# Issuing the inner-block moves from ScalarE instead of SyncE in a two-layer encoder trunk

## The diff under test

The transfers of the turned inner block (`move_blocks`) are taken out of SyncE's program and put into ScalarE's, in two lots of eight with one `split` between them. Their place there is fixed by counts of halves: after four copies behind the seven products. On ScalarE and VectorE, `op_inner` stands two halves earlier in `pair_head`, and one or two halves earlier behind the last pair. The point at which SyncE loads the next layer's memory tokens (`MEM_UNIT`) is two units earlier.

```diff
--- before.py
+++ after.py
@@ -93,23 +93,16 @@
     return j - 2 if p == 0 or j > PAIRS[p][0] + 1 else None
 
 
-SEVEN_UNITS, MOVES = [], {}
-PAIR_UNITS = 2 * KT // UNIT_KT
-u_ = N_UNITS - (2 * ACT_GROUPS * KT + NC * D_FF // P) // UNIT_KT + PAIR_UNITS
+SEVEN_UNITS = []
+u_ = N_UNITS - (2 * ACT_GROUPS * KT + NC * D_FF // P) // UNIT_KT + 2 * KT // UNIT_KT
 for (j0_, n_), pairs_ in zip(PARTS, PAIRS):
     for j_ in pairs_:
         SEVEN_UNITS.append(u_ + SEVEN_AT)
-        u_ += PAIR_UNITS
-        if j_ == 1 or j_ > pairs_[0]:
-            MOVES[u_ + 2], MOVES[u_ + 3] = (0,), (1,)
-    if n_ == PART:
-        SEVEN_UNITS += [u_ + SEVEN_AT, u_ + 2 * PART + SEVEN_AT]
-        MOVES[u_ + 2 * PART + 2], MOVES[u_ + 2 * PART + 3] = (0,), (1,)
-    else:
-        MOVES[u_ + 5] = (0, 1)
+        u_ += 2 * KT // UNIT_KT
+    SEVEN_UNITS += [u_ + SEVEN_AT, u_ + 2 * PART + SEVEN_AT] if n_ == PART else []
     u_ += NC * n_
 LAYER_HALVES = 2 * N_UNITS + EXTRA * len(SEVEN_UNITS)
-MEM_UNIT = N_UNITS - NC * LAST + 4
+MEM_UNIT = N_UNITS - NC * LAST + 2
 FFN_ORDER = [("a", 0), ("b", 0)]
 for p_, pairs_ in enumerate(PAIRS):
     FFN_ORDER += [(side, j_) for j_ in pairs_ for side in ("a", "b")] + [(p_, c_) for c_ in range(NC)]
@@ -278,22 +271,11 @@
 
         @block.sync
         def _(sp):
-            n = Counts()
             stream = weights.rearrange("l u p n -> (l u) p n")
 
             def load_memory(s):
                 kt = slice(s * HALF_KT, (s + 1) * HALF_KT)
                 sp.dma_start(memT[:, kt, :], memT_in[:, kt, :]).then_inc(mem_loaded[s], 16)
-
-            def move_blocks(part):
-                if part == 0:
-                    n.add("blocks")
-                    sp.wait_ge(blocks_turned, n.at("blocks"))
-                for f in range(2 * part, 2 * part + 2):
-                    for q in range(QUADS):
-                        sp.dma_start(moved[f * SQ:(f + 1) * SQ, q * SEQ:(q + 1) * SEQ],
-                                     blocks[q * SQ:(q + 1) * SQ, f * SEQ:(f + 1) * SEQ]
-                                     ).then_inc(blocks_moved[f], 16)
 
             def load_unit(u):
                 s = u % RAW_SLOTS
@@ -325,8 +307,6 @@
                     for s in range(FULL):
                         load_memory(s)
                 load_unit(u)
-                for part in MOVES.get(u % N_UNITS, ()):
-                    move_blocks(part)
             out_rows = out.rearrange("b (t p) d -> p (b t) d", p=P)
             for c in range(NC - 1):
                 sp.wait_ge(x_final, c + 1)
@@ -965,11 +945,21 @@
                         act.wait_ge(blocks_moved[f], n.at("inner", times=16 * QUADS))
                     act.activation(by_quadrant(m_hi, j), moved_by_token, ACT.Copy).then_inc(op_hi, 1)
 
+                def move_blocks(half):
+                    if half == 0:
+                        n.add("blocks")
+                        act.wait_ge(blocks_turned, n.at("blocks"))
+                    for f in range(2 * half, 2 * half + 2):
+                        for q in range(QUADS):
+                            act.dma_start(moved[f * SQ:(f + 1) * SQ, q * SEQ:(q + 1) * SEQ],
+                                          blocks[q * SQ:(q + 1) * SQ, f * SEQ:(f + 1) * SEQ]
+                                          ).then_inc(blocks_moved[f], 16)
+
                 def pair_head(summed, inner):
                     split(1)
                     if summed is not None:
                         silu_sums(summed)
-                    split(3)
+                    split(1)
                     if inner is not None:
                         op_inner(inner)
                 split(6)
@@ -979,18 +969,31 @@
                 silu_acc(0)
                 for p, (j0, groups) in enumerate(PARTS):
                     for j in PAIRS[p]:
-                        if j > 1:
+                        if j == 1:
+                            split(4)
+                        else:
                             pair_head(j - 1 if j > PAIRS[p][0] else None, waiting(p, j))
-                        split(4 if j == 1 else 2)
+                            split(4)
                         split_seven()
-                        split(6)
+                        split(4)
+                        if j == 1 or j > PAIRS[p][0]:
+                            move_blocks(0)
+                            split(1)
+                            move_blocks(1)
+                            split(1)
+                        else:
+                            split(2)
                     last = PAIRS[p][-1]
                     if groups == PART:
                         load_sums(m_sums, p + 2)
                         pair_head(last, last - 1)
-                        split(2)
+                        split(4)
                         split_seven()
-                        split(12)
+                        split(4)
+                        move_blocks(0)
+                        split(1)
+                        move_blocks(1)
+                        split(7)
                         split_seven()
                         split(6)
                         for c in range(0, NC, 2):
@@ -998,13 +1001,16 @@
                         load_sums(h_sums, 1)
                     else:
                         pair_head(last, last - 1)
-                        split(4)
+                        split(2)
+                        move_blocks(0)
+                        split(1)
+                        move_blocks(1)
+                        split(3)
+                        op_inner(last)
                         for k in range(2 * groups * NC - FULL):
                             split(1)
                             if layer + 1 < DEPTH and k % 2 == 0:
                                 op_mem(layer + 1, k // 2)
-                            if k == 1:
-                                op_inner(last)
                 for name in FFN_ORDER:
                     n.add(f"acc{FFN_ACC[name]}")
                 for j in range(1, ACT_GROUPS):
@@ -1694,12 +1701,11 @@
                         take_b(last_pair)
                         turn_inner()
                         split(4)
+                        op_inner(last_pair)
                         for k in range(2 * groups * NC - FULL):
                             split(1)
                             if layer + 1 < DEPTH and k % 2 == 1:
                                 op_mem(layer + 1, k // 2)
-                            if k == 1:
-                                op_inner(last_pair)
                             if k in (5, 7, 13):
                                 add_x(p, (5, 7, 13).index(k), 0, 0)
                             if layer + 1 < DEPTH and 7 < k < 8 + QUADS:
```

## The computation

```python
def hybrid_layer(x, mem, ...):
    ...   # three gated mixers, x = x + y @ w_out
    a, b = jnp.split(rms_norm(x, norm_ffn) @ w_gate_up, 2, axis=-1)
    return x + (jax.nn.silu(a) * b) @ w_down      # w_gate_up 2048 x 11264, w_down 5632 x 2048
```

## The kernel as it stood

| | |
|---|---|
| median of three runs | 2703.61 us (2702.51 to 2705.38) |
| the profiled execution's own time | 2705.38 us |
| its span in the trace | 2703.6 us |
| TensorE busy | 2684.1 us (99%) |
| VectorE busy | 2119.9 us (78%) |
| ScalarE busy | 1380.1 us (51%) |
| copy of one half to `w_hi` (L690, ScalarE) | 1061 ns mean, 863 times |
| low part of one half `w_lo` (L1036, VectorE) | 1232 ns mean, 917 times |
| issues `rows<-rows` (the moves, SyncE) | 352 of 32 KB, 3.0 us to landing |
| chain that ended last | PE 93%, DVE 3%, SyncE's queue 1%, others 1% or less |

### Its profile

One profiled execution on the slowest core, in us unless ns is written; L12 is line 12 of the kernel. 1 busy time (PEld: TensorE's weight loads), 2 busy tenths in 40 slices (PEclk: granted clock), 3 DMA queues, 4 the chain that ended last, 5 costly groups with the idle time before them and its releaser, 6 DMA issues.

```text
span 2703.6 us, 30644 instructions
## 1 busy us (share of the span) xinstructions
PE 2684.1 (99%) x11922; PEld 2221.7 (82%) x11922; DVE 2119.9 (78%) x2567; ACT 1380.1 (51%) x1635; POOL 119.7 (4%) x90
## 2 busy tenths in 40 slices
PE   9999999999999999999999999999999999999999
PEld 7888888888888888887788888888888888888877
DVE  7888566678798888987778885666887888888874
ACT  6555444445555555555454554444445554555543
POOL 0001000122000000000000010001210000000000
PEclk9999999999999999999999999999999999999999
DMA  9554555555555656555655545555555655556554
GB/s 367 197 190 160 183 203 202 193 192 208 196 214 201 223 194 211 213 209 196 223 186 187 191 160 183 199 205 194 189 198 194 217 211 211 203 201 217 203 210 133
DMA packets 94705, 545.36 MB, mean 202 GB/s; under 512 B 14528, under 2 KB 26048, under 8 KB 31968
## 3 DMA queue, kind: packets, MB, share of 16 engines
q1 hardware_dynamic: 91696, 535.22, 54.7%
q0 software_dynamic: 2288, 7.47, 1.0%
q10 hardware_dynamic: 576, 0.71, 0.1%
HBM read 529.72 MB, written 2.10 MB: 197 GB/s over the span
## 4 chain that ended last, share of the span: by engine, by line
PE 93%; DVE 3%; SPq 1%; DVEq 1%; ACT 1%; DMA 1%; issue 0%; POOL 0%; ACTq 0%
PE acc L417 27%; PE acc L418 27%; PE acc L419 27%; PE acc L456 2%; PE acc L458 2%; PE acc L457 2%; SPq L294 1%; PE tr L458 1%; PE tr L457 1%; PE tr L456 1%; DVE w_lo L1036 1%; PE acc L531 1%; DMA rows<-rows 0%; PE tr L543 0%; ACT w_hi L690 0%
## 5 line engine op out<-in xcount | busy, mean ns | idle before, releaser
L1036 DVE TENSOR_TENSOR w_lo<-raw,w_hi 128x1024 fp32r<-128x1024 f32 x917 | 1122.7, 1232 | 456.8 <-ACT w_hi L690 442.9
L690 ACT ACTIVATE w_hi<-raw 128x1024 fp32r<-128x1024 f32 x863 | 913.6, 1061 | 1026.3 <-PE acc L419 998.3
L417 PE MATMUL acc<-w_hi,b_hi 128*128 128x512 f32 x1728 | 674.4, 390 | 8.0 <-DVE b_lo L1587 6.0
L417 PE MATMUL acc<-w_hi,a_hi 128*128 128x512 f32 x1720 | 671.9, 391 | 5.3 <-DVE a_lo L1587 5.0
L418 PE MATMUL acc<-w_lo,b_hi 128*128 128x512 f32 x1728 | 673.1, 390 | 0.0
L419 PE MATMUL acc<-w_hi,b_lo 128*128 128x512 f32 x1728 | 673.0, 389 | 0.0
L418 PE MATMUL acc<-w_lo,a_hi 128*128 128x512 f32 x1720 | 670.7, 390 | 0.0
L419 PE MATMUL acc<-w_hi,a_lo 128*128 128x512 f32 x1720 | 670.4, 390 | 0.0
L417 PEld LDWEIGHTS acc<-w_hi,b_hi 128*128 128x128 f32 x1728 | 324.9, 188 | 76.9 <-DVE b_lo L1587 6.4
L417 PEld LDWEIGHTS acc<-w_hi,a_hi 128*128 128x128 f32 x1720 | 323.6, 188 | 73.5 <-DVE a_lo L1587 5.4
L419 PEld LDWEIGHTS acc<-w_hi,b_lo 128*128 128x128 f32 x1728 | 324.8, 188 | 67.6
(11 more groups left out here) (218 smaller groups left out, 1855.5 us busy)
## 6 DMA issues: line engine op xcount, KB each, us to landing
raw<-weights SPq DMA_DIRECT2D x484, 1024.0 KB, 4.8
rows<-rows SPq DMA_DIRECT2D x352, 32.0 KB, 3.0
bias<-bias_in POOLq DMA_DIRECT2D x24, 256.0 KB, 4.2
raw<-weights SPq DMA_DIRECT2D x7, 512.0 KB, 9.2
y<-memT_in SPq DMA_DIRECT2D x14, 256.0 KB, 6.5
rows<-mem_in SPq DMA_DIRECT2D x1, 2048.0 KB, 16.3
x<-xT_in SPq DMA_DIRECT2D x1, 2048.0 KB, 20.7
x<-x_in SPq DMA_DIRECT2D x1, 2048.0 KB, 7.6
```

The source lines that it names most:

```text
L417: pe.matmul(o, hi[:, kt + k, tok], wh, start=first and k == 0, stop=False)
L690: act.activation(w_hi[:, h % SPLIT_SLOTS, :], raw_half(r), ACT.Copy).then_inc(hi_ready, 1)
L1036: dve.tensor_tensor(w_lo[:, slot, :], src, w_hi[:, slot, :].bitcast(F32), ALU.subtract).then_inc(lo_ready, 1)
```

## A guess before measuring

TensorE, busy 99% of the span, was taken as the bound. Nine sets a layer at 5.7 us, about 3 for pair 10 and 2 for the last set made 56 us a layer, 112 in two: 2815 us, range 2755 to 2860.

## Measured

New time over old: 1.0502, so slower.

The kernel after takes 2839.27 us (median of four, 2838.41 to 2840.59) against 2703.5 us before: 1.0502 times, 95% interval 1.0483 to 1.0520. It is 136 us slower.

The account below looks back on a forecast made before the run.

Parts of the forecast that it names:

- The main cause: ScalarE's stream: 22 sets of 16 issues delay weight copies beyond the four buffered halves, so TensorE waits; slower 0.93.
- The price of an issue: ScalarE's queue: eight small transfers take 4.96 us to issue, the same as on SyncE.
- The first wait of a set: TensorE, behind the first eight issues: four halves last until 768.2, low part ends at 770.6, a wait of 2.4 us.
- the second: TensorE, behind the second eight issues: one half lasts until 773.3, low part ends at 776.6, 3.3 us more.
- one price of 5.7 us for nine sets a layer: TensorE's two waits behind the issues: 5.7 us for each of nine sets a layer.
- the operand sums: Pairs in which VectorE also forms operand sums: may add 2 us each; not in the sum.
- the clock: TensorE behind short waits: matmul records of 0.63 us instead of 0.39 would add more; none counted.
- The set of the pair before the last of each layer: Pair 10: costs about 3 us, since its delayed block already keeps TensorE waiting 6.0 us.
- The last set of each layer: The last set of transfers in each layer: costs about 2 us.
- the bound of 11 us: TensorE's two waits for the second-last inner block: the earlier inner block alone could save at most 11 us.
- The way out: ScalarE's queue: at about 0.2 us an issue no copy is late, time about 2696 us; faster 0.04.

## Afterwards

### Why the prediction was right in its mechanism, and where its sum fell short

The forecast was 2815 us, in a range of 2755 to 2860, slower with a chance of 0.93. Measured were 2839.3 us, 136 slower than before instead of 111.

**The main cause held.** ScalarE copies the weight halves for TensorE and may be at most four halves ahead. Each time an inner block is turned, 11 times in each of the two layers, the change makes it wait about 5 us for VectorE's transpose and then issue a set of 16 small transfers in two lots of eight, 5.1 us each, with one copy between. A copy and VectorE's low part take 2.3 us more. Together that is longer than TensorE's work on the four halves, of which 9.8 us are left when ScalarE stops, and TensorE runs dry. With nothing but the issuer changed, all else as before, the kernel took 2840.6 us: the whole loss. The wait alone, with no issues behind it, changed nothing measurable (2733.0 us with it, 2735.9 without, in kernels otherwise the same, both with the transfers on SyncE and the inner block's parts at their earlier place). So the main cause of the 136 us is the 16 issues in two long lots behind that wait, in the program of the engine that feeds TensorE.

**The price of an issue held.** It was assumed that ScalarE takes as long as SyncE, 4.96 us for eight. The trace after has 5.12 and 5.01 us, 612 ns median for one. The Trainium skill, page "DMA: Bandwidth & Descriptors", section "Issuing engines are not separate DMA queues", says that starting DMAs from several engines saves only the sequencer's time to initiate them, "which is usually small relative to the DMA itself". The first part agrees with these traces: ScalarE took as long over the issues as SyncE had (0.61 against 0.59 us), and TensorE gained nothing from the second queue. The second does not hold for these small transfers: 0.61 us of issuing stands against 1.9 us to landing, and sixteen of them are 10 us of the issuing engine. The queue did not fix the landing time: it was 3.0 us before, 1.9 us after, and 3.6 us when ScalarE issued the same transfers in four lots of four.

**The first wait of a set held, the second mostly did not.** Forecast were a wait of TensorE of 2.4 us behind the first eight issues and one of 3.3 us behind the second eight. Measured in the pair looked at were 2.79 and 0.48 us. The restart behind the second lot still came close to the forecast, since ScalarE's chain sets it: TensorE was delayed 5.1 us there (first wait, slow half and second wait: 2.79 + 1.8 + 0.48), against 5.7. What filled the gap was the clock. After the first wait TensorE resumed at full clock, fell to 0.50 within a microsecond and took 4.6 us for the half. In six of the 22 sets the clock stayed up, the half took 3.0 us, and the second wait was 2.0 to 2.9 us. From one restart to the next it was 5.07 us in the pair looked at and 5.08 us in one where the clock stayed up, so there the fall between the two lots cost nothing.

**The step that failed: one price of 5.7 us for nine sets a layer, with nothing in it for the operand sums or for the clock.** In some pairs VectorE also forms operand sums for the seven-product scheme. The prediction said that these may cost 2 us more each, and that short waits might slow the clock, and counted neither. The sum came to 112 us; the span grew by 134. From the starts of the sets in both traces:

- Four sets whose pairs form operand sums cost 9.9, 8.2, 9.8 and 9.5 us, 15 us more than counted. VectorE, caught up with, spends 3 us on the sums just when TensorE needs its low part, and a third wait of TensorE follows, of 2.6 us in three of them and 0.95 us in the fourth.
- The set of the pair before the last of each layer cost 5.3 and 5.5 us and not 3, 5 us more than counted for the two. The long wait before the down product shrank there, from 6.0 to 1.4 us in the first layer, as said, but it absorbed less than was counted.
- The four sets behind which a down product comes before the next set cost 7.0, 7.0, 7.5 and 5.4 us, 4 us more than counted. In the first three the clock fell behind the last wait, where nothing hides it. In the fourth it fell between the two lots and not again.
- The ten other sets cost 4.4 to 6.6 us, 56.5 us in all against 57. The last set of each layer cost 1.6 and about 0.3 us, against 2.

**What the clock cost.** In the kernel after, the fall came behind the last wait of a set in six sets more than before, at 1.6 us each (a half in 4.6 instead of 3.0 us), so about 10 of the 136 us are the clock's; this is an estimate from the trace, and no run took the fall away. The 47 us of longer busy time overstate it, since most falls only fill what would have been waiting, and some 10 us of it are records that no longer overlap around a stop. Where no second lot follows to hide it, it shows more: with only the first eight transfers moved to ScalarE the kernel took 2785.8 us, of which 53 us over before were idle time and about 23 us the clock. Fourteen of its twenty waits were followed by a fall.

**The gain that was there.** TensorE's two waits for the late inner block fell from 11.0 to 4.3 us in all, in agreement with the bound of 11 us. Moving the transfers alone had already brought them to 7.1 us. It is small beside 94 us of new waits. The earlier place of the inner block's high and low part is worth nothing by itself: with SyncE's transfers it made the kernel 32 us slower (2735.9 us), because ScalarE then stands 119 us waiting for transfers that land no sooner; with ScalarE's it made no difference (2839.3 against 2840.6 us).

**The way out that did not come.** Faster was tied to issues of about 0.2 us on ScalarE. They take 0.61. What does matter is how they lie among the copies: the same 16 issues in four lots of four, begun two copies later, took 2736.3 us, 103 us less than in two lots of eight. That is still 32 us more than before. The block lands later in it (it is taken at 779.17 instead of 775.93 us in the pair looked at), which is the likely cause; no run tested it.

### What to carry to other kernels

Issuing a DMA is work of the engine whose program it stands in, though its busy time doesn't show it: here ScalarE looked 51% busy, and 10 us of issues behind a 5 us wait cost 6 us each time. Compare the longest unbroken stop (wait plus issues) with the lead that the buffers give, not the total with the idle share, and split a lot that is longer. And when a stop reaches the matmul engine, count what it does to the clock as well, but only where no further wait hides it: here 14 of 20 waits of about 2.8 us were followed by a fall that cost another 1.6 us. Longer busy time is not yet a slower clock: look at the granted clock, since stops lengthen busy time too.

### What the runs showed of the hardware that was not expected

A wait of TensorE of about 2.8 us could bring the granted clock from 1.00 to 0.50, and did not always. With only the first eight transfers on ScalarE, 14 of 20 waits of 2.7 to 3.2 us were followed by a fall and six were not; with waits of 2.80 us at 822.26 and 2.72 us at 775.40, the first had records of 0.39 us behind it and a clock of 1.00, the second records of 0.63 us and a clock of 0.54. What decides it stays open. Where it fell there, it fell between 0.7 us before the restart and 1 us behind it. In the kernel after, TensorE restarts at 776.20 us, records are still 0.39 us at 776.76, and from 777.38 on they are 0.63 us. Single waits of 0.4 to 0.9 us brought no new fall: behind the wait of 0.48 us at 781.27 the records are 0.39 and 0.40 us.

The Trainium skill, page "TensorE: Matmul & The Clock Gate", section "HAM oscillation — how this bites in real kernels", describes a pattern of a short burst of matmuls and then a wait, over and over, each burst starting cold. The trace agrees in that waits that come again and again bring the clock down again and again; but here a long busy stretch comes before each set's first wait, the matmuls first behind it are often still at full clock, and 6 waits of 20 brought no fall.
